# Three rounded passes or one plain fp32 product in the first block of a two-block transformer

### Which function is being tuned?

```python
h = rmsnorm(x, norm1_g[l])
p = h @ w_in[l]
p_rwkv, q, k, v, gate_logits = jnp.split(p, IN_SPLITS, axis=-1)
y_a = rwkv7_bidirectional(p_rwkv, ...) @ w_o_rwkv[l]
y_b = neighbourhood_attention_2d(q, k, v, q_gain[l], k_gain[l], rpb[l]) @ w_o_na[l]
g_a, g_b = jnp.split(jax.nn.sigmoid(gate_logits + b_gate[l]), 2, axis=-1)
x = x + (g_a * y_a + g_b * y_b) @ w_out[l]
x = x + hierarchical_moe(rmsnorm(x, norm2_g[l]), ...)
```

### What does the change do?

The three-pass products of `stage_heads` and `stage_merge` become single fp32 matmuls from the ring slot and the unsplit activations. The splits of weights, of `h`, of the branch inputs and of the mix go, and so does the joining of `h` in `stage_core`. A ring slot is given back when the last product of its unit has run. The parts of the second block keep their three-pass products.

```diff
+    def unit(self, pe):
+        w, landed, full = self.take()
+        pe.wait_ge(landed, full)
+        return w
 # stage_heads, TensorE
-                    w.ready(pe, u)
+                    w = k.unit(pe)
                     if u >= 3:
                         bank_free(u - 3)
                     for half in range(2):
                         for kt in range(4 * half, 4 * half + 4):
                             if u == 0:
-                                pe.wait_ge(h_rested.sem, h_rested.at(kt + 1))
-                            mm = product(pe, k.ps[:, u % 3, :], w.parts(u, kt * P, (kt + 1) * P), (h[0][:, kt, :], h[1][:, kt, :]),
-                                         kt == 0, kt == DB - 1)
+                                pe.wait_ge(h_scaled.sem, h_scaled.at(kt + 1))
+                            mm = pe.matmul(k.ps[:, u % 3, :], w[:, kt * P:(kt + 1) * P], h[:, kt, :], start=kt == 0, stop=kt == DB - 1)
                         if half:
-                            mm.then_inc(w.done.sem, w.done.up())
+                            mm.then_inc(k.used, 1)
 # stage_heads, ScalarE
-                w.round(act, 0)
-                for b in range(DB):
-                    act.wait_ge(h_scaled.sem, h_scaled.at(b + 1))
-                    act.copy(h[0][:, b, :], scaled_x[:, b % 4, :]).then_inc(h_rounded.sem, h_rounded.up())
-                    if b == 3:
-                        w.round(act, 1)
...
-                    if u + 2 < len(units):
-                        w.round(act, u + 2)
 # stage_heads, VectorE
-                scale_x(0)
-                scale_x(1)
-                w.rest(dve, 0)
                 for b in range(DB):
-                    rest_x(b)
-                    if b + 2 < DB:
-                        scale_x(b + 2)
-                    if b == 4:
-                        w.rest(dve, 1)
+                    scale_x(b)
...
-                    if u + 2 < len(units):
-                        w.rest(dve, u + 2)
 # stage_core, VectorE
-                def join(b):
-                    dve.tensor_tensor(k.A[:, b, :], h[0][:, b, :], h[1][:, b, :], ALU.add).then_inc(h_joined.sem, h_joined.up())
 # stage_merge, TensorE: branch units
-                            mm = product(pe, k.ps[:, o_bank(i) + j, :], w.parts(i, (4 * j + kt) * P, (4 * j + kt + 1) * P),
-                                         y_parts(4 * j + kt), kt == 0, kt == 3)
-                            if j and kt == 0:
-                                mm.then_inc(k.used, 1)
-                    mm.then_inc(w.done.sem, w.done.up())
+                            mm = pe.matmul(k.ps[:, o_bank(i) + j, :], w[:, (4 * j + kt) * P:(4 * j + kt + 1) * P], y_of[:, kt, :],
+                                           start=kt == 0, stop=kt == 3)
+                    mm.then_inc(k.used, 1)
 # stage_merge, TensorE: output units
-                        mm = product(pe, k.ps[:, i, :], w.parts(8 + i, kt * P, (kt + 1) * P), mix_parts(kt), kt == 0, kt == DB - 1)
-                        if kt == 0:
-                            mm.then_inc(k.used, 1)
-                    mm.then_inc(w.done.sem, w.done.up())
+                        mm = pe.matmul(k.ps[:, i, :], w[:, kt * P:(kt + 1) * P], gate(kt), start=kt == 0, stop=kt == DB - 1)
+                    mm.then_inc(k.used, 1)
 # stage_merge, ScalarE and VectorE: every w.round, w.rest, rounding copy and mix_rest goes
```

More of the change, by code:

```diff
@@ L321, in stage_heads @@
 def stage_heads(k, h, rT, rkT, rvT, lora, yT, kkT, vt, row, up, hsum):
-    scaled_x, raw, sq, std, root = kkT, vt[:, 0:2, :], vt[:, 2:4, :], row, up[:, 0, 0:P]
+    raw, sq, std, root = vt[:, 0:2, :], vt[:, 2:4, :], row, up[:, 0, 0:P]
     units = HEAD_UNITS
     with ExitStack() as st:
-        w = Split(k, st, 3)
         keep = k.sb("keep", [P, 15], st)
@@ L339, in stage_heads @@
             x_in, got = [k.sig(f"x_landed{i}") for i in range(4)], k.sig("load")
-            h_scaled, h_rounded, h_rested = (k.sig(x) for x in ("h_scaled", "h_rounded", "h_rested"))
+            h_scaled = k.sig("h_scaled")
             kept, scaled, shifted = k.sig("kept"), k.sig("scaled"), k.sig("shifted")
@@ L504, in leave @@
                     ps = k.ps[:, u % 3, :]
-                    w.wait(act, u)
+                    act.wait_ge(k.used, k.after(u))
                     if kind == "r":
@@ L655, in scale_x @@
                 def scale_x(b):
-                    if b >= 4:
-                        dve.wait_ge(h_rested.sem, h_rested.at(b - 3))
-                    dve.scalar_tensor_tensor(scaled_x[:, b % 4, :], k.xT[:, b, :], k.col("norm1_g", b), norm.factors,
+                    dve.scalar_tensor_tensor(h[:, b, :], k.xT[:, b, :], k.col("norm1_g", b), norm.factors,
                                              ALU.mult, ALU.mult).then_inc(h_scaled.sem, h_scaled.up())
-                def rest_x(b):
-                    dve.wait_ge(h_rounded.sem, h_rounded.at(b + 1))
-                    dve.tensor_tensor(h[1][:, b, :], scaled_x[:, b % 4, :], h[0][:, b, :], ALU.subtract).then_inc(h_rested.sem, h_rested.up())
                 for b in range(1, DB):
@@ L958, in stage_core @@
             m_ready, m_done, y_ready, y_done = (k.sig(x) for x in ("m_ready", "m_done", "y_ready", "y_done"))
-            h_joined, gate_left = k.sig("h_joined"), k.sig("gate_left")
+            gate_left = k.sig("gate_left")
             def rows_of(d):
@@ L987, in gates @@
                                 pe.wait_ge(gate_left.sem, gate_left.at(u - 1))
-                        if u == 0 and at == 0:
-                            pe.wait_ge(h_joined.sem, h_joined.at(kt + 1))
                         w = k.ring[:, (k.taken_at_stage + u) % RING, kt * P:(kt + 1) * P]
-                        mm = pe.matmul(k.ps[:, 2 + u % 2, at:at + 256], w, k.A[:, kt, at:at + 256],
+                        mm = pe.matmul(k.ps[:, 2 + u % 2, at:at + 256], w, h[:, kt, at:at + 256],
                                        start=s == 0, stop=s + 2 >= STEPS, skip_group_check=True)
@@ L1366, in keep_output @@
                         dve.tensor_tensor(out, out, by_parity(6), ALU.add).then_inc(y_done.sem, y_done.up())
-                def join(b):
-                    dve.tensor_tensor(k.A[:, b, :], h[0][:, b, :], h[1][:, b, :], ALU.add).then_inc(h_joined.sem, h_joined.up())
                 bias(0)
-                for b in range(5):
-                    join(b)
                 for t in range(N + 2):
@@ L1383, in _ @@
                         middle(t)
-                    if t == 0:
-                        for b in range(5, DB):
-                            join(b)
                     for lv in range(1, FAST):
@@ L1477, in stage_merge @@
         stat = k.sb("gn_stat", [P, 2, NT * RH], st)
-        w = Split(k, st, 3, LATE)
         wm, part = k.sb("w_mod", [P, 4, UNIT], st), k.sb("mod_part", [P, 2, UNIT], st)
         norm = Norm(k, st, 7, store=(lora, up[:, 1, 0:P]))
[L1482 to L1486, removed]
         def o_bank(i):
             return 2 * (1, 0, 2, 3)[i % 4]
-        def mix_parts(b):
-            return gate_r(8 + b), gate_r(b)
         with k.block() as block:
@@ L1497, in stage_merge @@
                 k.sig("gn_" + x) for x in ("gate_ready", "chain", "var_done", "rooted", "v_used", "done", "turned", "copied"))
-            ya_rounded, ya_rested, yb_rounded, yb_rested = (k.sig(x) for x in ("ya_rounded", "ya_rested", "yb_rounded", "yb_rested"))
             g_done, m_done, h_done, x_done = k.sig("g_done"), k.sig("mix_done"), k.sig("half_done"), k.sig("x_done")
-            rounded, rested = k.sig("rounded"), k.sig("rested")
             wr_in, wr_scaled = k.sig("router_landed"), k.sig("router_scaled")
@@ L1537, in _ @@
                 for i in range(8):
-                    w.ready(pe, i)
+                    w = k.unit(pe)
                     if i < 2:
@@ L1541, in _ @@
                     elif i < 4:
-                        pe.wait_ge(y_copied.sem, y_copied.at(1))
+                        pe.wait_ge(y_copied.sem, y_copied.at(RB))
                     else:
                         pe.wait_ge(m_done.sem, m_done.at(i - 3))
-                    for j in (1, 0):
+                    for j, y_of in ((1, ybT), (0, yaT)):
                         for kt in range(4):
[L1547 to L1551, removed]
-                            mm = product(pe, k.ps[:, o_bank(i) + j, :], w.parts(i, (4 * j + kt) * P, (4 * j + kt + 1) * P),
-                                         y_parts(4 * j + kt), kt == 0, kt == 3)
-                            if j and kt == 0:
-                                mm.then_inc(k.used, 1)
-                    mm.then_inc(w.done.sem, w.done.up())
+                            if i == 0 and j == 0:
+                                pe.wait_ge(y_copied.sem, y_copied.at(kt + 1))
+                            mm = pe.matmul(k.ps[:, o_bank(i) + j, :], w[:, (4 * j + kt) * P:(4 * j + kt + 1) * P], y_of[:, kt, :],
+                                           start=kt == 0, stop=kt == 3)
```

(30 more changed lines are left out.)

### What did one profiled run look like?

One profiled execution on the slowest core, in us unless ns is written; L12 is line 12 of the kernel. 1 busy time (PEld: TensorE's weight loads), 2 busy tenths in 40 slices (PEclk: granted clock), 3 DMA queues, 4 the chain that ended last, 5 costly groups with the idle time before them and its releaser, 6 DMA issues. The chain is left out here.

```text
span 2095.9 us, 42448 instructions
## 1 busy us (share of the span) xinstructions
PE 1930.3 (92%) x18014; PEld 1432.8 (68%) x18014; DVE 1017.8 (49%) x1836; ACT 633.9 (30%) x1172; POOL 264.8 (13%) x459
## 2 busy tenths in 40 slices
PE   6999999999999869877899998999998899999997
PEld 4776678787748733222678775477787777888886
DVE  6666544434278721110458655465665673333333
ACT  4555432332132212211337331112211333322321
POOL 1000152342100011111000000012322001100100
PEclk9999999999999879999799999999999999999998
DMA  5222100000057899999722102320001242322331
GB/s 197 83 80 66 46 26 13 23 13 13 23 193 243 305 358 410 409 409 405 279 99 64 57 21 90 138 71 23 23 3 63 92 131 81 99 92 91 100 100 41
DMA packets 73985, 265.82 MB, mean 127 GB/s; under 512 B 10966, under 2 KB 11478, under 8 KB 72784
## 3 DMA queue, kind: packets, MB, share of 16 engines
q1 hardware_dynamic: 60848, 225.69, 29.5%
q10 hardware_dynamic: 7488, 25.95, 3.5%
q0 software_dynamic: 5472, 11.59, 1.5%
HBM read 254.57 MB, written 17.30 MB: 130 GB/s over the span
## 5 line engine op out<-in xcount | busy, mean ns | idle before, releaser
L216 DVE TENSOR_TENSOR weights_lo<-ring,weights_hi 128x1024 fp32r<-128x1024 f32 x140 | 173.3, 1239 | 146.1 <-ACT weights_hi L212 146.1
L212 ACT CAST weights_hi<-ring 128x1024 fp32r<-128x1024 f32 x140 | 146.1, 1045 | 258.2 <-PE ps L242 254.5
L241 PE MATMUL ps<-wide_b_round,weights_hi 128*128 128x512 f32 (+1 forms) x384 | 141.2, 368 | 0.0
L240 PE MATMUL ps<-wide_b_round,weights_hi 128*128 128x512 f32 (+1 forms) x360 | 131.1, 364 | 2.1 <-DVE wide_a_round L3949 2.1
L242 PE MATMUL ps<-wide_b_round,weights_lo 128*128 128x512 f32 (+1 forms) x360 | 130.3, 362 | 0.0
L240 PE MATMUL ps<-mlp_hi,weights_hi 128*128 128x512 f32 x320 | 125.7, 393 | 4.1 <-DVE mlp_lo L3899 4.1
L241 PE MATMUL ps<-mlp_lo,weights_hi 128*128 128x512 f32 x320 | 125.0, 391 | 0.0
L242 PE MATMUL ps<-mlp_hi,weights_lo 128*128 128x512 f32 x320 | 125.0, 391 | 0.0
L241 PE MATMUL ps<-wide_a_round,weights_hi 128*128 128x512 f32 x256 | 101.2, 395 | 0.0
L240 PE MATMUL ps<-wide_a_round,weights_hi 128*128 128x512 f32 x216 | 92.9, 430 | 3.7 <-DVE wide_b_round L663 3.7
L991 PE MATMUL ps<-wide_a,ring 128*128 128x256 f32 x320 | 87.6, 398 | 0.7 <-issue 0.7
(11 more groups left out here) (625 smaller groups left out, 4057.5 us busy)
## 6 DMA issues: line engine op xcount, KB each, us to landing
ring<-stream_in SPq DMA_DIRECT2D x210, 512.0 KB, 3.5
moe_ring<-stream_in SPq DMA_DIRECT2D x112, 512.0 KB, 13.4
w_mod<-w_mod_in ACTq DMA_DIRECT2D x40, 512.0 KB, 6.5
wide_b<-stream_in SPq DMA_DIRECT2D x32, 512.0 KB
xT<-w_mod_in SPq DMA_DIRECT2D x16, 512.0 KB, 4.3
na_rel<-rel_in POOLq DMA_DIRECT2D x4, 640.0 KB, 6.2
mod_acc<-mod_part ACTq DMA_DIRECT2D x5, 512.0 KB, 6.2
ring<-mod_acc SPq DMA_DIRECT2D x1, 2560.0 KB, 18.5
```

The costliest lines, as they stand in the source:

```text
L212: act.copy(self.hi[:, i % self.n, :], w).then_inc(self.cast.sem, self.cast.up())
L216: ins = eng.tensor_tensor(self.lo[:, i % self.n, :], self.unit(i)[0], self.hi[:, i % self.n, :], ALU.subtract)
L240: pe.matmul(out, left[0], right[0], start=start, stop=False, **kw)
L241: pe.matmul(out, left[0], right[1], start=False, stop=False, **kw)
```

### What were the times without the change?

| | before |
|---|---|
| time, median of 2 runs | 2109.85 us (2109.08 to 2110.61) |
| span of the profiled execution | 2095.9 us |
| TensorE busy | 1930.3 us (92%) |
| VectorE busy | 1017.8 us (49%) |
| ScalarE busy | 633.9 us (30%) |
| mean granted TensorE clock | 0.966 |
| instructions | 42448 |
| heads stage | about 20 to 240 us |
| merge stage | about 576 to 730 us |

### Faster or slower?

Run time went up by 2.3%.

The first timing gave 2154.21 us (2151.63 to 2156.79, 2 runs) against 2109.85 us: a ratio of 1.0229, with a 95% interval of 1.0164 to 1.0295. Timed again beside the kernel before, the changed kernel took 2155.76 us (2142.82 to 2160.74) against 2105.81 us: 1.0236 (1.0193 to 1.0279), that is +50 us. Single executions of one kernel lie up to 23 us apart, so a stage's length in a trace says more here than one total.

The account below looks back on a forecast made before the run. The prediction took TensorE to bound the kernel where the change acts: 53.8 us for dearer products, less 5.4 (first unit), 6 (waits) and 3 (estimate), gave +39 us, so 2149 us, slower by 1.9%, range 2136 to 2160.

Parts of the forecast that it names:

- 3 elsewhere: Low-clock stretch of the first unit and joins at the head of the recurrence: some 3 us back, as an estimate.
- the 2% to which 0.39 had been given: Whole kernel: slower by over 2%, chance 0.39; within 2% had 0.59, faster by over 2% had 0.02.
- The main cause: Projections, branch and output products: TensorE bounds, each product 0.16 us dearer; 336 outside the first unit make +53.8 us.
- The weight splits' relief: VectorE and ScalarE: the 43 weight splits removed mostly come off engines that have room; no separate size given.
- First unit: Start of heads stage: no wait for rounding, remainders and weight split; unit ends near 31.8 instead of 37.16, -5.4 us.
- Waits: Attention steps (3.1 us) and router sums of output units (4.0 us): TensorE's waits on VectorE shrink by about 6 us.
- its other one, that TensorE comes later: Attention steps and output units: second reason, beside VectorE's lighter load, for TensorE's waits shrinking by about 6 us.
- The strongest rival: Attention steps and output units: VectorE and ScalarE pace them, relief returns nearly all 54 us; about 2112 us, no separate chance.

### Why was the prediction right, and what it missed?

**What the prediction said.** TensorE bounds the stages that change; 336 products get 0.16 us dearer each, +54 us; 5.4 us come back in the first unit, 6 in waits of TensorE, 3 elsewhere; +39, 2149 us, range 2136 to 2160. Measured: 2154.21 us at first, later 2155.76 us against 2105.81 us. Both are in the range, but above the sum. By medians they lie just beyond the 2% to which 0.39 had been given, and the 95% intervals of the ratio (1.0164 to 1.0295 and 1.0193 to 1.0279) leave open on which side.

**The main cause holds.** A three-pass product cost 0.70 us and a plain fp32 product costs 0.86 us, two passes started 0.43 us apart. With the merge stage alone changed, branch units took 54.9 instead of 43.9 us, +11.0 for 64 products, or 0.17 us each. From the second projection unit to the last TensorE took 202.6 us before and 231.5 us after, +28.9 for 208 products, after 3.3 us of idle time in it had gone; that is 0.155 us each. The Trainium skill, in "FP8 and Floating Point Precision", section TensorE Precision Notes, puts true fp32 at four passes through the array. The trace records two matmuls for each product, each started 0.43 us after the last, while a rounded pass of the same shape starts 0.23 us after the last: the two together take the time of 3.7 rounded passes, near the four of the page, and three rounded passes win.

**The weight splits' relief was worth 1 us.** The prediction had put their work on engines that have room. With all 43 weight splits put back on ScalarE and VectorE beside the plain products, the kernel took 2156.28 us against 2155.76 without them; the first unit began 0.9 us later, and branch and output units kept their lengths to 0.1 us.

**First unit, right.** The second unit began 5.7 us earlier (31.5 instead of 37.16 us); 5.4 had been put down. The 3 us allowed besides, for the low-clock stretch of the first unit and the joins, did not come: that stretch ended before 37.16 and so was in the 5.4 already, and the recurrence that had held the joins got longer.

**Waits, too small and for a wrong reason.** Some 6 us had been put down for TensorE's waits on VectorE in both stages. In the heads stage 3.3 us of idle time went, as forecast. In the output units more came back: 64 products at 0.16 us should have cost 10.2 us, and the stage grew by 1.3 (63.4 to 64.7), so 8.9 came back. TensorE's idle time there fell from 6.3 to 1.0 us, which is 5.3; the other 3.6 are about what the clock gave, 0.94 before and 1.00 after. The stage before is not steady: in the other two profiles that had it, it took 62.9 and 64.9 us, where the new one took 64.7 in all five that had it. The prediction gave VectorE's lighter load as a reason. With the weight splits put back VectorE was nearly as busy in this stage as before the change (50.7 and 52.0 us), and the stage still took 64.7 us, so it was not that. What is left of the prediction's reasons is its other one, that TensorE comes later. What it adds that the mix, the input of the output product, is no longer split was not tested; the one wait on it had been 1.0 us.

**Missed: the seam between heads stage and recurrence.** The diff gives a ring slot back after a unit's last product and no longer after its split. SyncE's queue was held by that slot until 263 us, with the recurrence's small constants behind it. TensorE's gap before the recurrence was 5.65 us instead of 0.83, and the two groups of matmuls behind it, at half clock, took 1.8 us more. With only these loads moved ahead the gap fell to 0.83 us and both groups ran at full clock; the median went from 2155.76 to 2149.81 us, a difference within the spread of the executions. None of the rows that the prediction read shows this; it stood in the diff, in the place of one semaphore increment.

**Missed: the clock behind it.** With plain projections the first recurrence, in which only the joins changed, took 341.6 to 353.8 us in five profiles, against 333.1 to 333.8 us in three with split projections, and the difference is stretches at a granted clock near 0.5, right after steps of small matmuls with TensorE three quarters busy (in the first profile after, 20 us that cost 9.3). With only the heads stage changed the kernel lost 35 to 41 us, of which 28 lie in that stage. Over 24 timed executions with plain projections and 41 of the kernel before, the low clock cost about 7.6 us more with plain projections, an estimate from span and mean clock with an error of 2 us, and about 3 of it lie behind the gap at the seam. The Trainium skill has the clock fall after idle gaps of TensorE, in "TensorE: Matmul & The Clock Gate", section HAM oscillation. The low level after the 5.65 us gap is of that kind. The stretch at the recurrence's end is not explained by it: the same steps left TensorE 78% busy in the kernel before, at full clock, and a stretch near the end stayed when the gap at the seam was gone. A short one, 5 us at a mean of 0.66, also came in the second profile of the kernel before, and the untouched second recurrence has some in every kernel, so they are not peculiar to plain projections. Why there should be more of them behind plain projections stays open; the joins, missing from the same kernels, were not tested apart.

**Of the sum.** Heads 23.3, seam 4.8, merge 12.7 (0.4 + 11.0 + 1.3), experts -1.6 give +39 us, the forecast to the microsecond, but that is luck: the seam's cost, which the prediction did not have, and the 3 us that did not come are made up for by the larger give-back of the output units, by a lower price in the projections (0.155 instead of 0.16 us), and by the experts' 1.6 us, which is no more than that stage varies between profiles (346.3 to 349.3 us). The rest up to the measured 44 to 50 us fits the estimate for the clock. The strongest rival had been that VectorE and ScalarE pace these stages and their relief returns nearly all; it is refuted by the measured +44 to +50 us, and by the weight splits put back.

### What carries over to other kernels?

Three rounded passes of 128x512 cost less than one plain fp32 product (0.70 against 0.86 us here), so where TensorE is the bound the split is worth its work on other engines as long as these have room; price a pass by the distance between starts of weight loads, not by the recorded duration of a matmul. When a change moves the point at which a buffer is given back, follow that semaphore into the queue that waits for it and read what stands behind the wait: here four small loads behind one wait cost a gap of 5 us between two stages. And where single executions differ by some 20 us, compare stage by stage, with the granted clock beside each, before a total is explained.

### What did the runs show of the hardware?

A recorded fp32 matmul of 128x512 lasts 592 ns in the trace and the next one starts 0.43 us after it; a rounded one lasts 0.39 us and the next starts after 0.23 us. The share of time in weight loads fell from 68% to 64% while the kernel became slower and TensorE stayed full: the Trainium skill, in "Perfetto Trace Analysis", section Identifying the Most-Contended Engine, takes that share, beside the rate of useful work, as a measure of TensorE's headroom, and for fp32 this case's numbers run against it (in the branch units 54.9 us of TensorE busy, 24.3 us of weight loads, no gap between matmuls). The half clock (the lower of two levels, 1.2 and 2.4 GHz) came after the gap of 5.65 us at the seam, and also at the end of the recurrence, where TensorE had just been 76% busy with no idle time of over 1.2 us. With split projections it was seen there once in three profiles, for some 3 us after an idle time of 1.55 us; with plain projections in all five, for 17 to 24 us. With only the merge stage changed, some 3 us of it also followed a gap of 0.83 us at the seam.
